# An eight-core encoder block: weight loads in another ring of homes, a small reduction one column block later on TensorE, and two small pieces of work ahead of the first data

## The diff under test

The homes of the loads are put in another order: slot 5 leaves the first round, so that load 13 goes to LATE[0], free once KV has been used, and slot 5 is taken again by load 19. The later homes are reordered too. The sums of squares go from after block 0 to after block 1, and the spreading from after block 1 to after block 2. TensorE makes 16 products of ones (128x128 by 128x128) into a bank that is written again later, before it waits for the first data. ScalarE copies one element of ones before it waits for the parameters.

```diff
+WARM = 16
...
-FIRST_HOMES = [0, 1, 2, 3, 4, *AFTER_LX, 5, *AFTER_KV]
-RING = [0, 1, 2, 3, 4, *AFTER_LX, 5, *AFTER_KV[:2], OLD_GATES, OLD_XC, *OLD_LRU, OLD_XS, *AFTER_KV[2:]]
+FIRST_HOMES = [0, 1, 2, 3, 4, *AFTER_LX, *AFTER_KV]
+RING = [5, 0, 1, 2, 3, 4, AFTER_LX[0], OLD_GATES, OLD_XC, AFTER_LX[1], *AFTER_KV[:3], OLD_LRU[0], OLD_XS, *OLD_LRU[1:],
+        *AFTER_KV[3:]]
 RAW_SLOTS = len(RING)
 SLOT = [0, 1, 2, 3, 4, 5, *FIRST_HOMES]
 SLOT += [RING[i % RAW_SLOTS] for i in range(N_LOADS - len(SLOT))]
...
+            act.wait_ge(const_ready, 1)
+            nc.scalar.activation(stat(FIRST), ones[:, 0:1], ACT.Copy)
             act.wait_ge(prm_in, 16)
             for i in range(2):
                 x_hi(i)
...
+            pe.wait_ge(const_ready, 1)
+            for _ in range(WARM):
+                mm(ps[:, B_SS, 0:P], ones[:, :], ones[:, :], start=True, stop=True)
             for i in range(2):
                 pe.wait_ge(x_high, i + 1)
...
-                if n == 0:
-
-                    pe.wait_ge(const_ready, 1)
+                if n == 1:
+
                     pe.wait_ge(sq_step, 4)
                     for t in range(NT):
                         ins = mm(ps[:, B_SS, t:t + 1], sq[:, 0, P * t:P * t + P], ones[:, 0:1], start=True, stop=True)
                     ins.then_inc(ss_done, 1)
-                if n == 1:
+                if n == 2:
 
                     pe.wait_ge(diag_ready, NT)
```

More of the change, by code:

```diff
@@ L211, in build @@
         rope_q = const("ropeq", 2 * OWN).rearrange("p (a n) -> p a n", a=2)
-        MS, RSTD, RDUP, KSS, KMS, KR2, KF, QSS, QMS, QR2, FROW, MX, NBIAS, PSUM_E, RSUM, SS2, MS2, RD2, SSF, MSF, RF, HALF_R = (
-            0, 4, 8, 12, 16, 20, 24, 28, 29, 30, 31, 32, 36, 40, 44, 48, 49, 50, 51, 53, 55, 56)
+        MS, RSTD, RDUP, KSS, KMS, KR2, KF, QSS, QMS, QR2, FROW, MX, NBIAS, PSUM_E, RSUM, SS2, MS2, RD2, SSF, MSF, RF, HALF_R, FIRST = (
+            0, 4, 8, 12, 16, 20, 24, 28, 29, 30, 31, 32, 36, 40, 44, 48, 49, 50, 51, 53, 55, 56, 60)
         def stat(c, n=1):
```

## The program it belongs to

```python
h = rmsnorm(x, norm1_g)                     # x: 512 x 1024, float32
proj = h @ w_in                             # 1024 x 3488
q_a, kv_a, k_rope_raw, lru_x, lru_y, gate_logits = split(proj)
attn = mla_mixer(q_a, kv_a, k_rope_raw, ...) @ w_o_attn      # 8 heads, softmax over all 512 keys
rec = (gelu(lru_y) * rglru_bidir(lru_x, ...)) @ w_o_lru      # convolution, gates, two scans over tokens
g_attn, g_rec = split(sigmoid(gate_logits))
x = x + (g_attn * attn + g_rec * rec) @ w_out
h2 = rmsnorm(x, norm2_g)
x = x + (silu(h2 @ w_ffn_gate) * (h2 @ w_ffn_up)) @ w_ffn_down   # d_ff = 2816
return rmsnorm(x, final_g)
```

## Where the time went without the edit

| what | value |
|---|---|
| time, median of 3 runs | 220.97 us (220.01 to 220.99) |
| profiled execution's own time | 221.32 us |
| its span on the slowest core | 219.5 us (other cores from 213.1) |
| PE, DVE, ACT, POOL busy | 186.2, 80.1, 70.8, 22.3 us |
| HBM read | 62.90 MB, 288 GB/s over the span |
| PE, tenths busy in 40 slices | 0099969999999999999988798999998996567770 |
| PEclk, granted clock in tenths | 9999866999889998889999999988898889999998 |
| DMA, tenths busy | 5999999998003999999999999999999999999921 |

### Profiler output for the unedited kernel

How to read it: one execution, slowest core, us unless ns; L and a number is a source line. 1 busy time by engine, 2 the same in 40 slices (tenths; PEclk the granted TensorE clock), 3 DMA queues, 4 the chain that set the end, 5 groups by cost and what they waited for, 6 DMA issues and landing times.

```text
span 219.5 us, 2255 instructions; the slowest of 8 cores (213.1 to 219.5 us)
## 1 busy us (share of the span) xinstructions
PE 186.2 (85%) x863; PEld 97.2 (44%) x863; DVE 80.1 (37%) x157; ACT 70.8 (32%) x122; POOL 22.3 (10%) x53
## 2 busy tenths in 40 slices
PE   0099969999999999999988798999998996567770
PEld 0078858897777853343483232333332232121210
DVE  0276756696230799348992402001002000020103
ACT  0557801319593988497241001030000001000001
POOL 2011010250170224001120000100000000000000
PEclk9999866999889998889999999988898889999998
DMA  5999999998003999999999999999999999999921
GB/s 69 257 332 306 310 349 325 330 333 319 37 1 118 293 310 318 330 328 336 351 327 328 345 345 343 351 325 355 330 319 323 332 256 336 344 327 354 379 116 48
DMA packets 10236, 63.32 MB, mean 288 GB/s; under 512 B 1264, under 2 KB 1264, under 8 KB 3952
## 3 DMA queue, kind: packets, MB, share of 16 engines
q1 hardware_dynamic: 10224, 63.16, 87.7%
HBM read 62.90 MB, written 0.26 MB: 288 GB/s over the span
## 4 chain that ended last, share of the span: by engine, by line
PE 45%; issue 36%; DMA 5%; DVE 5%; SPq 3%; ACT 3%; POOL 1%; POOLq 0%; DVEq 0%
PE ps L1073 15%; PE ps L1032 7%; DMA raw<-in_wts 5%; PE ps L969 5%; SPq L387 2%; PE ps L1060 2%; PE ps L1045 2%; PE ps L1046 2%; ACT lru L529 2%; PE ps L1044 2%; PE ps L1166 2%; PE ps L1127 2%; PE ps L1154 1%; PE ps L1153 1%; DVE lru L717 1%
## 5 line engine op out<-in xcount | busy, mean ns | idle before, releaser
L969 PE MATMUL ps<-x_hl,w_hi 128*128 128x512 f32 x64 | 23.2, 467 | 10.4 <-ACT w_hi L516 10.4
L1073 PE MATMUL ps<-late,mix 128*64 128x512 f32 (+1 forms) x88 | 19.6, 580 | 3.8 <-DMA late<-in_wts 3.8
L969 PEld LDWEIGHTS ps<-x_hl,w_hi 128*128 128x128 f32 x64 | 15.0, 236 | 13.8 <-issue 10.4
L427 POOL TENSOR_TENSOR st<-st,nhalf 128x1 f32<-128x1 f32 (+1 forms) x5 | 3.7, 743 | 132.4 <-DVE st L944 76.3
L1032 PE MATMUL ps<-xc,gw 128*128 128x512 f32 x32 | 16.6, 656 | 0.0
L1073 PE MATMUL ps<-raw,mix 128*64 128x512 f32 (+1 forms) x72 | 15.6, 575 | 0.6 <-DMA raw<-in_wts 0.4
L921 DVE SCALAR_TENSOR_TENSOR s_buf<-ps,st,s_buf 128x512 f32<-128x512 f32 (+1 forms) x2 | 1.4, 686 | 36.8 <-issue 25.3
L663 ACT ACTIVATE s_buf<-ps,st 128x512 f32<-128x512 f32 (+1 forms) x3 | 2.0, 652 | 38.7 <-PE ps L1073 38.7
L969 PE MATMUL ps<-x_hl,w_lo 128*128 128x512 f32 x32 | 13.8, 469 | 0.0
L1073 PEld LDWEIGHTS ps<-late,mix 128*64 128x64 f32 x88 | 6.1, 139 | 15.5 <-issue 9.6
L559 ACT ACTIVATE lru<-lru,dec 128x512 f32<-128x512 f32 x16 | 12.1, 814 | 0.0
(11 more groups left out here) (182 smaller groups left out, 294.1 us busy)
## 6 DMA issues: line engine op xcount, KB each, us to landing
raw<-in_wts SPq DMA_DIRECT2D x17, 1024.0 KB, 22.0
late<-in_wts SPq DMA_DIRECT2D x17, 1024.0 KB, 17.6
lru<-in_wts SPq DMA_DIRECT2D x8, 1024.0 KB, 29.4
late<-in_wts SPq DMA_DIRECT2D x4, 768.0 KB, 29.8
raw<-in_wts SPq DMA_DIRECT2D x3, 768.0 KB, 31.2
xc<-in_wts SPq DMA_DIRECT2D x2, 1024.0 KB, 26.2
xs<-in_wts SPq DMA_DIRECT2D x2, 1024.0 KB, 31.1
raw<-in_xT SPq DMA_DIRECT2D x3, 512.0 KB, 10.1
```

Source lines behind the costliest of these rows:

```text
L969: return mm(ps[:, n, :], unit(u, 2)[w][:, i, P * n:P * n + P], x_hl[:, k, x, :], start=start, stop=stop)
L1073: ins = mm(ps[OWN * side:OWN * side + OWN, bank, 0:width], lhs, raw_slot(l)[:, col:col + width], start=not i and not n, stop=i == count - ...
```

## On the chip

New time over old: 0.9469, so faster.

The changed kernel takes 208.86 us (median of 4 runs, 208.41 to 209.06) against 220.95 us for the kernel before (220.01 to 220.99): 12.1 us less. The ratio is 0.9469, 95% interval 0.9425 to 0.9514. The forecast was 208.5 us.

What follows compares the result with a forecast made beforehand. The stream of weights was taken to set the end; 8.7 us from the homes and 4 to 5 us from the sums leave 1 to 2 of 14.6 us of hole, a gain of about 13 us: 208.5 us, range 205.5 to 213.5 us.

Steps and rivals of the forecast that it cites:

- The new homes were to bring 8.7 us: Load 13, after the first loads: waits for KV (58.25 us) instead of QA (66.90 us), bringing the stream forward 8.7 us.
- The later sums of squares were to bring KV's end forward by 4 to 5 us: TensorE before KV's end: no wait for the sums and the clock held, 4 to 5 us, KV ending near 54 us.
- The products of ones and the one-element copy (the start pieces) were to count for less than 1 us: Kernel start: less than 1 us, as first products wait for weights and the loads behind them not for TensorE or ScalarE.
- Of the hole 1 to 2 us were to be left, and the gain was to be 13 us: DMA idle in 50 to 70 us: of 14.6 us some 1 to 2 us left, a gain of about 13 us.
- The way to the other side: Around 100 us: SyncE blocks on a home in use, the 14 us hole returns, 222 us; 0.02 for slower by over 0.5%.

## Review

### Why the prediction was right

**The main cause.** The end of this kernel follows the stream of weights, and the change closes a hole in it: the DMA engines idled for 14.6 us between 50 and 70 us before, and for 0.7 us after, and the time fell by 12.1 us, from 220.95 to 208.86 us. The hole stood because the load with the second piece of GR had as its home the buffer that QA still held, and SyncE issues in order, so that every later load stood behind it. With the homes alone put in the new order the kernel took 213.33 us, and with all of the change but the homes 215.11 us. In both the kernel before and the changed one TensorE waits for the last load to land (0.53 and 0.56 us), and 7.7 and 7.8 us later the kernel ends. It also fits that, from the issue of that load to the end of the slowest core it takes nearly the same time in the kernel before, the changed kernel and five kernels with parts of the change, whatever brought the issue forward (where the load waits for KV, its issue is taken as the start of the products behind KV). The table has the slowest cores.

| kernel | load issued at, us | span, us | issue to end, us |
|---|---|---|---|
| before | 66.9 | 219.5 | 152.6 |
| products of ones and copy alone | 64.6 | 219.5 | 154.9 |
| later sums with products of ones and copy | 61.4 | 213.1 | 151.7 |
| later sums alone | 60.4 | 214.1 | 153.7 |
| new homes alone | 57.1 | 211.3 | 154.2 |
| all of the change | 52.3 | 207.3 | 155.0 |
| new homes and later sums | 51.7 | 206.8 | 155.1 |

The issue moves over 15.2 us, and the stretch behind it stays within 3.4 us. By the medians over the eight cores of each kernel the issue moves over 13.9 us (64.9 us before, 51.0 us with new homes and later sums), and the stretch stays within 151.6 to 153.4 us. The changed kernel with its later homes in the old order is not in the table and lies outside both bands: in its profiled execution (214.58 us) the stretch is 158.0 us on the slowest core and 154.8 us by the median.

**The new homes were to bring 8.7 us: right.** That was the distance from the end of KV to the end of QA. With the new homes put into the kernel before and nothing else, it took 213.33 us and not 221.32 us, 8.0 us less. TensorE was hardly faster in that run up to the end of KV (56.6 us by the median of the cores, 57.0 us before); on the slowest core it still idled 2.84 us ahead of the sums of squares and had a granted clock of 0.50 in 30 to 35 us. With the later sums, the products of ones and the copy already in, the new homes brought less: from 215.11 to 208.86 us, 6.3 us.

**The later sums of squares were to bring KV's end forward by 4 to 5 us: right.** The whole shift was larger. KV ended at 52.31 us and not at 58.25 us on the slowest core, 5.9 us earlier. Of this 21.41 - 20.25 = 1.2 us lie ahead of the sums: on that core VectorE began its low parts of the second half of LX earlier. From there to the end of KV it took 32.1 us and not 36.8 us, 4.8 us less. TensorE no longer idles for the sums of squares (1.69 us before), does them in 0.95 us and not 1.79 us, and runs the next 5 us at a granted clock of 1.00, that is 2.4 GHz, where it had 0.50, 1.2 GHz. Of the 4.8 us, 0.9 us are not the sums' doing: the second half of KV took 6.66 us before, at a granted clock of 0.86, and 5.72 us after, at 1.00, and it also took 5.72 us with the new homes and the sums in their old place. Between the two kernels with the new homes that differ in the sums alone, the stretch went from 34.9 to 30.7 us by the median of the cores, 4.2 us, and the time from 213.33 to 208.62 us. The Trainium skill ("TensorE: Matmul & The Clock Gate", section "Part 1: The HAM clock gate") says that TensorE's default is the throttled clock and that activity releases it; by this rule idling is paid for twice, once as a wait and once in the products behind it, and here the trace agrees: 0.50 behind the wait, 1.00 without it.

**The products of ones and the one-element copy (the start pieces) were to count for less than 1 us: right.** Added alone to the kernel before they gave 221.46 us against 221.32 us. On the slowest core of the changed kernel they do what they look like: the first eight products of LX took 2.09 us and not 3.75 us, and ScalarE's table load of 1.28 us came at 0.72 us and not at 6.26 us. The Trainium skill ("ScalarE: Activation LUTs", section "What ACT_TABLE_LOAD costs") gives about 1283 ns for the load itself, and the trace agrees. But the second half of LX needs weights that land no earlier. TensorE then waited 2.24 us for their low parts, and the granted clock was 0.72 in 20 to 25 us and 0.81 in 25 to 30 us; in the same kernel without the start pieces the wait was 0.93 us, the clock was 1.00 in both windows, and the time was 208.62 us, no worse than 208.86 us, though its ratio to the kernel before, 0.9538 (0.941 to 0.9666), is too wide to exclude a loss.

**Of the hole 1 to 2 us were to be left, and the gain was to be 13 us: the mechanism right, the sizes off by a little.** 0.7 us were left on the slowest core (0.1 to 3.0 us over the eight) and the gain was 12.1 us, so the term of 13 us was 0.9 us too large. A gain of 13 us would also have given 220.97 - 13 = 208.0 us and not the 208.5 us of the forecast; the half us between them has no working, and it brought the forecast nearer by luck. On the slowest core the load is issued 14.6 us earlier (66.9 to 52.3 us), but the span is only 12.2 us shorter, as the stretch from issue to end is 155.0 us and was 152.6 us. No cause is shown for these 2.4 us. That the load queues behind others that are still landing does not explain them, since with the start pieces alone, where the DMA engines had run dry before the issue (9.3 us of idle in 50 to 70 us), the stretch was 154.9 us. By the medians of the cores it was 152.6 against 152.2 us, so most of it may be the scatter between cores.

**The way to the other side did not come about.** It was feared, with 222 us as its price, that a later home still in use near 100 us would bring the hole back. SyncE did pause between 86.38 and 94.04 us, but the DMA share in 90 to 110 us was 0.99, as the loads in flight covered the pause. With the later homes in their old order it was 0.99 as well. Whether the new order of the later homes is worth anything by itself was not settled: with the old one the time was 210.69 and 211.28 us, with a ratio to the kernel before of 0.9529 (0.9468 to 0.959), which overlaps the changed kernel's 0.9469 (0.9425 to 0.9514).

### What to carry to other kernels

Where one engine issues all transfers in order, a single transfer whose buffer is released late stops all behind it: look in the issuing engine's waits for the longest one for a buffer during which the DMA engines run dry (here 21.7 us of waiting and 14.6 us of idle), and give that transfer a buffer that is released earlier, even if the total of buffers stays the same. Where the stream sets the end, time saved on TensorE counts only as far as it lets a blocked transfer be issued sooner; time saved ahead of a wait for data brought nothing that could be measured here (221.46 against 221.32 us). Work that depends on a slow chain of other engines can be put one block of independent products later; here that saved the wait and the slow clock behind it, 4.2 us in all.

### What the runs showed that had not been expected

- On the slowest core of the changed kernel a slow stretch stood in the place of the one at the start: TensorE idled 2.24 us for the second half of LX, and the granted clock was 0.72 in 20 to 25 us and 0.81 in 25 to 30 us, where without the products of ones and the copy it idled 0.93 us and kept 1.00. That the start pieces cause it is not shown. In 25 to 30 us the clock was 0.83 or less on seven of the eight cores of the changed kernel, but on one of eight with the start pieces alone, and on two of eight with the later sums alone, where there are none. There the slowest core idled 2.04 us at this place and kept 1.00 in both windows.
- The 16 products of ones appear as 32 matrix products in the trace and take 6.39 us on the slowest core of the changed kernel, from 0.98 to 7.37 us. On that core the first high parts of the weights were ready at 5.55 + 0.63 = 6.18 us, and the first product of LX began only at 7.13 us. There 16 were too many by about 0.9 us.
- With the stream setting the end, a granted clock of 0.81 late in the kernel cost little: with the new homes alone core 2 had 0.81 from 130 to 190 us and core 0 had 1.00, the DMA share was 0.99 or 1.00 on both, and their spans were 211.3 and 210.6 us.
